# Two norms and the up projection in one block, with the first products behind four input tiles

## The diff under test

Both stages become one block, without the barrier between them. The first product of chunk 0 waits for four tiles of the input instead of for all eight and the barrier, the fifth product moves to stand behind it, and the second waits for tile 7. VectorE forms T[0] after tile 3 and T[1] to T[3] after tile 7. The holding products go from 75 to 45. The remaining edits shift counts of semaphores that the two stages now share.

```diff
+    def sum_early_tiles(self, dve, tiles):
+        made, x, T = self.m.tally("token_sums"), lambda k, h: self.tokens(0, k, h), self.inputs[0][1]
+        dve.wait_ge(*tiles.at(4))
+        dve.tensor_tensor(T[0], x(0, 1), x(0, 0), ALU.subtract).then_inc(made.up(), 1)
+
+    def sum_late_tiles(self, dve, tiles, vacated=None):
+        made, x, T = self.m.tally("token_sums"), lambda k, h: self.tokens(0, k, h), self.inputs[0][1]
+        dve.wait_ge(*tiles.at(KT))
+        dve.wait_ge(*made.at(1))
+        dve.tensor_tensor(T[1], x(1, 1), T[0], ALU.subtract).then_inc(made.up(), 1)
+        if vacated:
+            dve.wait_ge(*vacated)
+        dve.tensor_tensor(T[2], x(1, 1), x(0, 1), ALU.subtract).then_inc(made.up(), 1)
+        dve.wait_ge(*made.at(2))
+        dve.tensor_tensor(T[3], x(1, 0), T[1], ALU.subtract).then_inc(made.up(), 1)
...
+        if tiles and n == 0:
+            pe.wait_ge(*tiles.at(4))
         first()
...
+        if tiles and n == 0:
+            fifth()
+            pe.wait_ge(*tiles.at(KT))
         if n == 0:
             second()
...
-        fifth()
+        if not tiles or n:
+            fifth()
...
-            hold_clock(m, pe, spare, 75)
+        hold_clock(m, pe, spare, 45)
...
-            for k in range(KT + 1):
-                if k < KT:
+        for late in range(2):
+            for k in range(4 * late, 4 * late + 5):
+                if k < 4 * late + 4:
                     dve.wait_ge(*scaled.at(k + 1))
                     dve.scalar_tensor_tensor(m.XT[:, k, :], rows[:, k, :], m.p(first, k), m.XT[:, k, :], ALU.mult, ALU.add).then_inc(kept.up(), 1)
-                if k:
+                if k > 4 * late:
                     if k == 1:
                         dve.wait_ge(*m.tally("second_root").at(1))
                     dve.wait_ge(*kept.at(k))
-                    dve.scalar_tensor_tensor(m.B[0][:, k - 1, :], m.XT[:, k - 1, :], m.p(second, k - 1), norms.r2, ALU.mult, ALU.mult)
-        m.issue_weights(block)
+                    dve.scalar_tensor_tensor(m.B[0][:, k - 1, :], m.XT[:, k - 1, :], m.p(second, k - 1), norms.r2, ALU.mult, ALU.mult).then_inc(normalised.up(), 1)
+            (seven.sum_late_tiles if late else seven.sum_early_tiles)(dve, normalised)
...
     with m.stage() as block:
+        for what in MEANS:
+            m.banks.plan(("mean", what))
         for j in range(n_chunks):
             seven.chunk(("ffn_up", 0, j))
+        two_norms(m, block, seven, m.B[1], "norm_mix_post", "norm_ffn_pre")
...
             for j in range(n_chunks):
-                seven.multiply(pe, j)
+                seven.multiply(pe, j, tiles=m.tally("input_tiles"))
...
-            seven.sum_tokens(dve)
             for j in range(n_chunks):
...
-    yield lambda: two_norms(m, m.B[1], "norm_mix_post", "norm_ffn_pre")
     yield lambda: feed_forward(m)
```

More of the change, by code:

```diff
@@ L668, in sum_weights, with multiply @@
         pool.tensor_tensor(s(2), w(0, 0), w(1, 0), ALU.subtract).then_inc(made.up(), 1)
-    def multiply(self, pe, n, tokens_left=False, pause=None, gap=lambda at: None):
+    def multiply(self, pe, n, tokens_left=False, pause=None, gap=lambda at: None, tiles=None):
         m, bk, T, x = self.m, self.bk, self.inputs[n][1], lambda k, h: self.tokens(n, k, h)
@@ L3366, in second_merge @@
         m.issue_weights(block)
+MEANS = ("residual", "square", "gained", "cross")
 class TwoNorms:
@@ L3405, in early_sums, with two_norms @@
             dve.wait_ge(*step.last())
-def two_norms(m, rows, first, second):
+def two_norms(m, block, seven, rows, first, second):
     bk = m.banks
     norms = TwoNorms(m, rows, first, second)
[L3412 to L3438, removed]
-            hold_clock(m, pe, spare, 75)
[L3441 to L3457, removed]
-            for n, k in enumerate(norms.LATE):
[L3459 to L3486, removed]
-            for k in range(KT + 1):
-                if k < KT:
@@ new lines, in two_norms, with _, whole, by_tiles @@
+    spare = m.spare_bank(*[("mean", what) for what in MEANS])
+    @block.tensor
+    def _(pe):
+        over_d = m.c("ones_over_d")
+        def whole(what, total):
+            pe.wait_ge(*bk.vacant(("mean", what)))
+            pe.matmul(bk.bank(("mean", what))[:, :], over_d, total, start=True, stop=True).then_inc(bk.full_sem(("mean", what)), 1)
+        def by_tiles(what, total, tiles, made):
+            pe.wait_ge(*bk.vacant(("mean", what)))
+            bank = bk.bank(("mean", what))
+            pe.matmul(bank[:, :], over_d, total, start=True, stop=False)
+            for n, k in enumerate(norms.LATE):
+                pe.wait_ge(*m.tally(made).at(n + 1))
+                ins = pe.matmul(bank[:, :], over_d, tiles[:, k, :], start=False, stop=k == KT - 1)
+            ins.then_inc(bk.full_sem(("mean", what)), 1)
+        whole("residual", norms.residual_sum)
+        by_tiles("square", norms.square_sum, m.B[3], "row_squares2")
+        by_tiles("gained", norms.gained_sum, m.B[5], "gained")
+        pe.wait_ge(*m.tally("cross_sums").at(1))
+        whole("cross", norms.cross_sum)
+        hold_clock(m, pe, spare, 45)
@@ new lines, in _ @@
+    @block.scalar
+    def _(act):
+        act.preload_act_table_set("natural_log_exp_and_others")
+        norms.squares(act, norms.LATE, m.B[3])
+        act.wait_ge(*bk.made(("mean", "square")))
+        act.activation(norms.root, bk.bank(("mean", "square"))[:, :], ACT.Ln, bias=m.small[:, CHANNEL_EPS]).then_inc(bk.free_sem(("mean", "square")), 1)
+        act.wait_ge(*bk.read_done(("mean", "square")))
+        act.activation(norms.r1, norms.root, ACT.Exp, scale=-0.5).then_inc(m.tally("first_root").up(), 1)
+        act.wait_ge(*m.tally("second_mean").at(1))
+        act.activation(norms.mean, norms.mean, ACT.Ln, bias=m.small[:, CHANNEL_EPS]).then_inc(m.tally("act_step").up(), 1)
+        act.wait_ge(*m.tally("act_step").last())
+        act.activation(norms.r2, norms.mean, ACT.Exp, scale=-0.5).then_inc(m.tally("second_root").up(), 1)
@@ new lines, in _, with scale @@
+    @block.vector
+    def _(dve):
+        step, scaled, kept, normalised = m.tally("dve_step"), m.tally("scaled_residuals"), m.tally("residual_tiles"), m.tally("input_tiles")
+        norms.crosses(dve, norms.LATE)
+        for n, k in enumerate(norms.LATE):
+            dve.wait_ge(*m.tally("crosses").at(n + 1))
+            ins = dve.tensor_tensor(norms.cross_sum, norms.cross_sum, m.B[4][:, k, :], ALU.add)
+            if k < KT - 1:
+                ins.then_inc(step.up(), 1)
+                dve.wait_ge(*step.last())
+        ins.then_inc(m.tally("cross_sums").up(), 1)
+        def scale(k):
+            dve.tensor_tensor(rows[:, k, :], rows[:, k, :], norms.r1, ALU.mult).then_inc(scaled.up(), 1)
+        dve.wait_ge(*m.tally("first_root").at(1))
+        for k in norms.EARLY:
+            scale(k)
+        mean = norms.mean
+        dve.wait_ge(*bk.made(("mean", "gained")))
+        dve.tensor_tensor(mean, bk.bank(("mean", "gained"))[:, :], norms.r1, ALU.mult).then_inc(bk.free_sem(("mean", "gained")), 1)
+        dve.wait_ge(*bk.read_done(("mean", "gained")))
+        dve.wait_ge(*bk.made(("mean", "cross")))
+        dve.scalar_tensor_tensor(mean, bk.bank(("mean", "cross"))[:, :], 2.0, mean, ALU.mult, ALU.add).then_inc(bk.free_sem(("mean", "cross")), 1)
+        dve.wait_ge(*bk.read_done(("mean", "cross")))
+        dve.tensor_tensor(mean, mean, norms.r1, ALU.mult).then_inc(step.up(), 1)
+        dve.wait_ge(*step.last())
+        dve.wait_ge(*bk.made(("mean", "residual")))
+        dve.tensor_tensor(mean, bk.bank(("mean", "residual"))[:, :], mean, ALU.add).then_inc(bk.free_sem(("mean", "residual")), 1)
+        dve.wait_ge(*bk.read_done(("mean", "residual")))
+        dve.tensor_scalar(mean, mean, 0.0, None, ALU.max).then_inc(m.tally("second_mean").up(), 1)
+        for k in norms.LATE:
+            scale(k)
+        for late in range(2):
+            for k in range(4 * late, 4 * late + 5):
+                if k < 4 * late + 4:
@@ L3702, in late_squares @@
             self.square_late(act, 1, 0)
-            act.wait_ge(*self.squared.at(2))
+            act.wait_ge(*self.squared.at(4 + 2))
             self.gain(act, range(4, 8), 0)
@@ L3709, in late_squares @@
             self.square_late(act, 0, 1)
-            act.wait_ge(*self.squared.at(4))
+            act.wait_ge(*self.squared.at(4 + 4))
             self.gain(act, range(4, 8), 1)
@@ L3726, in mean @@
         for n, p in enumerate((h, 1 - h)):
-            pe.wait_ge(*self.squared.at(2 * h + n + 1))
+            pe.wait_ge(*self.squared.at(4 + 2 * h + n + 1))
             for k in (2 * p, 2 * p + 1):
@@ L3733, in scale @@
         m, part, tiles = self.m, self.half(h), slice(4 * group, 4 * group + 4)
-        dve.wait_ge(*self.gained.at(8 + 4 * h + 4 if group else 4 * h + 4))
+        dve.wait_ge(*self.gained.at(4 + (8 + 4 * h + 4 if group else 4 * h + 4)))
         if group == 0:
@@ L3741, in add @@
         m, part, tiles = self.m, self.half(h), slice(4 * group, 4 * group + 4)
```

(4 more changed lines are left out.)

## What the kernel has to compute

```python
def rms_norm(x, g):
    y = x * lax.rsqrt(jnp.mean(x * x, axis=-1, keepdims=True) + NORM_EPS)
    return y * g

    mixed = (g_rwkv * o_rwkv + g_s5 * o_s5) @ w_out[l]
    x = x + rms_norm(mixed, norm_mix_post[l])
    h = rms_norm(x, norm_ffn_pre[l])
    f = conv_ffn(h, ffn_w_up[l], ffn_conv_w[l], ffn_conv_b[l], ffn_w_down[l])
    x = x + rms_norm(f, norm_ffn_post[l])
```

## Baseline

| | |
|---|---|
| time, median of three runs | 3333.02 us (3331.34 to 3335.48) |
| time of the profiled execution | 3338.32 us |
| its span | 3336.7 us |
| granted TensorE clock, mean | 0.98 |
| TensorE matmul busy | 3176.6 us (95%) |
| VectorE busy | 1555.5 us (47%) |
| GpSimd busy | 923.3 us (28%) |
| issue of the last weight load ahead of the norms (up chunk 1) | 2892.47 us |
| such a load (2048 KB), issue to landing, median | 7.7 us |

### Its profile

The page is one execution under the profiler, slowest core; times in us unless marked ns, Lnnn a source line. Parts: engine busy times, 40 slices in busy tenths (PEclk is TensorE's granted clock), DMA queues, the critical chain, the costliest instruction groups (busy, mean ns, idle before and its releaser), DMA issues. The chain is left out here.

```text
span 3336.7 us, 42510 instructions
## 1 busy us (share of the span) xinstructions
PE 3176.6 (95%) x16668; PEld 2372.5 (71%) x16668; DVE 1555.5 (47%) x2783; ACT 864.2 (26%) x1926; POOL 923.3 (28%) x577
## 2 busy tenths in 40 slices
PE   8999999999999999999999899999979999999998
PEld 7857788864444687688887544447767778788887
DVE  4575523441111465747785311124487652664552
ACT  4364312121111254523341211112321122211101
POOL 4224243420000341221002200013246542254352
PEclk9999999999999999999999999999989899999999
DMA  4261122238898322021333488873111222222221
GB/s 157 101 246 51 51 79 98 76 142 292 325 327 324 145 97 76 29 98 70 114 126 126 184 325 327 324 282 156 48 73 38 86 93 76 76 76 76 101 90 62
DMA packets 55179, 470.95 MB, mean 141 GB/s; under 512 B 5825, under 2 KB 12353, under 8 KB 31553
## 3 DMA queue, kind: packets, MB, share of 16 engines
q1 hardware_dynamic: 31152, 381.09, 31.5%
q0 software_dynamic: 21136, 78.39, 6.0%
q10 hardware_dynamic: 2688, 8.65, 0.7%
HBM read 506.65 MB, written 63.18 MB: 171 GB/s over the span
## 5 line engine op out<-in xcount | busy, mean ns | idle before, releaser
L679 PE MATMUL bank<-B,ring 128*128 128x256 f32 x5072 | 1122.2, 382 | 30.9 <-DVE B L798 9.5
L679 PEld LDWEIGHTS bank<-B,ring 128*128 128x128 f32 x5072 | 969.1, 192 | 174.7 <-issue 41.8
L663 POOL TENSOR_TENSOR ring<-ring 128x1024 f32<-128x1024 f32 (+1 forms) x68 | 163.3, 2401 | 1084.9 <-DMA ring<-in_w_static 574.6
L829 ACT ACTIVATE B<-bank 128x256 f32<-128x256 f32 x512 | 194.8, 384 | 1025.7 <-PE bank L679 1018.6
L2137 PE MATMUL bank<-ring,B 128*128 128x512 f32 x960 | 419.1, 594 | 0.5 <-issue 0.3
L679 PE MATMUL bank<-XT,ring 128*128 128x256 f32 x1472 | 338.0, 384 | 20.6 <-DMA ring<-in_w_static 9.7
L2137 PEld LDWEIGHTS bank<-ring,B 128*128 128x128 f32 x960 | 180.2, 190 | 219.0 <-issue 218.4
L679 PEld LDWEIGHTS bank<-XT,ring 128*128 128x128 f32 x1472 | 282.4, 193 | 63.1 <-issue 14.5
L2212 DVE TENSOR_TENSOR B<-B,bank 128x512 f32<-128x512 f32 x46 | 31.6, 687 | 467.6 <-PE bank L2137 407.1
L2156 PE MATMUL bank<-ring,B 128*128 128x512 f32 x512 | 226.5, 595 | 4.0 <-ACT B L2195 2.5
L792 DVE TENSOR_TENSOR B<-bank,B 128x256 f32<-128x256 f32 x136 | 55.7, 422 | 290.5 <-PE bank L679 289.9
(11 more groups left out here) (550 smaller groups left out, 4096.6 us busy)
## 6 DMA issues: line engine op xcount, KB each, us to landing
ring<-in_w_expert SPq DMA_DIRECT2D x96, 2048.0 KB, 9.0
ring<-in_w_static SPq DMA_DIRECT2D x78, 2048.0 KB, 7.7
B<-in_w_expert SPq DMA_DIRECT2D x42, 2048.0 KB
slots_y<-B POOLq DMA_DIRECT2D x52, 512.0 KB, 27.5
B<-slots_x POOLq DMA_DIRECT2D x44, 512.0 KB
slots_x<-B POOLq DMA_DIRECT2D x23, 512.0 KB, 16.1
ring<-s_tables SPq DMA_DIRECT2D x4, 2048.0 KB, 8.9
s_tables<-tmp POOLq DMA_DIRECT2D x8, 512.0 KB, 4.6
```

The lines of the kernel that those rows point to most:

```text
L663: pool.tensor_tensor(s(0), w(1, 0), w(1, 1), ALU.add).then_inc(made.up(), 1)
L679: ins = pe.matmul(out, left, right, start=start and k == 0, stop=k == count - 1, skip_group_check=not start)
L829: return lambda act, p, h, i, src: act.activation(dest(p, h, i), src, ACT.Copy)
```

## A guess before measuring

VectorE's chain was taken to set the start of the up projection: 16.7 us late less 6.9 gained made 9.8 us later, plus about 1 us for TensorE's clock. Predicted 3343.5 us, range 3337 to 3348.

## Timing with the edit

Change in run time: +0.19%.

| | before | with the change |
|---|---|---|
| median time, 14 runs each | 3330.16 us (3324.53 to 3337.75) | 3336.47 us (3332.09 to 3339.87) |
| ratio, 95% interval | | 1.0019 (1.0012 to 1.0027) |
| profiled execution: time, span | 3338.32, 3336.7 us | 3338.82, 3337.2 us |

The kernel is slower by 6.3 us (by the interval 4.0 to 9.0). The spans of the two traces differ by 0.5 us only, because work that the change doesn't touch took 7.2 us less in the one trace than in the other: the first VectorE operation of the norms starts at 2893.28 us before and at 2886.12 after. So stretches are compared, not times from the span's start.

A forecast was written before the change was run, and what follows sets the result against it.

The forecast's parts named there:

- starting behind input tile 3 gains 6.9 us: Start of the up projection: first product could start at 2914.4 us instead of 2921.26, with nothing given back behind it.
- GpSimd starts its sums with the norms: Barrier gone: GpSimd's sums of chunks 0 and 1 start at about 2893.3 us, each of eight letting one VectorE operation through.
- the chain would be 16.7 us late: VectorE chain before the up projection: scalings end at 2919.6 us, where before the four ended at 2902.94; 16.7 us late.
- The pitch of a pair: VectorE operations taking turns with GpSimd sums: the first eight end near 0.7 + 7 x 2.95 us after 2893.3.
- TensorE's idle time would cost about 1 us by a lower clock: TensorE idles about 13 us before the delayed cross mean and may resume at a lower clock: about 1 us more, estimated.
- the sums might slip into VectorE's own waits: Strongest other side: sums cost VectorE nothing, the 6.9 us come through, 3326.1 us; faster by over 0.2% was given 0.09.

## Looking back

### Why the prediction was right in direction and too high in size

The forecast was a slower kernel at 3343.5 us (range 3337 to 3348), 10.5 us above the 3333.0 then known. Measured were 3336.47 us against 3330.16: slower by 6.3 us, 0.19%, at a time 0.5 us below the range.

The main cause of the slowdown: with the barrier between the norms and the up projection gone, GpSimd's eight weight sums start with the norms instead of after them and take turns with the VectorE chain that decides when the up projection can start. The traces show it: VectorE operations that followed each other every 0.66 us now follow every 2.73 us, one to each sum. The first residual tile is written 14.33 us later, counted from the first operation of the norms, and the early start gives back 6.67 us, so the first product comes 7.66 us later. With four of the sums held back until the last input tile, and so only four beside the chain, it was 6.12 us late and the kernel ran in the time of before (ratio 1.0000, 0.9991 to 1.0009); with seven held back and one beside it the chain was not late at all and the kernel was faster (0.9989, 0.9980 to 0.9998). With all eight beside the chain and the early start taken away the ratio was 1.0036 (1.0022 to 1.0050), and the first product came 14.21 us later than before.

Point by point:

- That starting behind input tile 3 gains 6.9 us: right, 6.67 in the trace. Nothing was given back behind it: from the first product to the end both kernels took 415.44 us.
- That GpSimd starts its sums with the norms, for both chunks, and lets one VectorE operation through per sum: right; eight sums ran back to back from 0.34 us after the first cross product began.
- That the chain would be 16.7 us late: this is the step that failed in size; it was 14.33. The pitch of a pair, one sum and one VectorE operation, was put at 2.95 us without a working; it measured 2.73, as a sum beside a VectorE operation of 512 columns took 2.62 to 2.79 us, only 0.3 to 0.4 more than alone. Over the eight pitches from the first operation of the chain to the ninth that is 1.8 us. Another 0.55 us came back behind them, where VectorE had waited 0.31 and 0.24 us for means that were now ready before it asked; the forecast carried the delay on unchanged.
- That TensorE's idle time would cost about 1 us by a lower clock: the clock did fall, to 0.50 (1.2 GHz) after the idle of 10.15 us, but only the cross mean and holding products ran at it. The mean was ready before VectorE asked for it, and the first product ran at 1.00. With 40 more holding products in the idle time the clock stayed up and the first product came no sooner (35.68 us against 35.64).
- The level: the median of 14 runs of the kernel before is 2.9 us below that of the three runs that the forecast started from. Of the 7.0 us between 3343.5 and 3336.47, 2.9 are this level, 2.8 are the pitch, the waits and the clock (10.5 forecast, 7.7 in the trace), and 1.4 lie between the trace's 7.7 and the 6.3 of the times, within their interval. With the kernel before still at 3333.0 us, 6.3 us more would have been 3339.3, inside the range: the range was missed by the level and the size of the delay together.
- That the sums might slip into VectorE's own waits, giving 3326.1 us: this holds for one sum, whose delay of 2.1 us met the 1.64 us that VectorE had waited for the first root and the short waits for means, and not for eight.

What stays open: that two engines take turns is read from the traces' start times and lengths; why the turns go one to one, and overlap by 0.3 us (2.73 us where 2.35 and 0.66 make 3.01), was not tried. Nor was a kernel with two or three sums beside the chain, or with none. The times of the four experiments, taken from their ratios, lie up to 2.3 us off what their traces give when added up, within their intervals; each trace is one execution.

### What to carry to other kernels

A barrier also holds back engines that have nothing to do with the chain. Before taking one out, list for every engine the first work behind it, and ask what it will then run beside: here eight GpSimd sums, which cost nothing behind the barrier, made a VectorE chain 14.3 us late and the kernel 6.3 us slower. Where such work must be ready early, let in only what fits into the other engine's waits, and check that what is held back is still ready in time; here half of the work early gave no gain, one eighth of it gave 0.11% (interval 0.02 to 0.20).

### What was not expected of the hardware

- With all eight sums beside the chain TensorE idled 2.04 us ahead of the first product and its granted clock stayed at 1.00. With one sum beside the chain it idled 2.55 us behind the first products; the clock was still 1.00 as it went on, and then 0.64 and 0.51 over four microseconds, at a cost of 1.95 us. With 40 more holding products it idled 4.39 us, followed by 0.50 and 0.74, at a cost of 1.46 us. So in the second of these a wait of 2.55 us cost 4.50 us in all. Each is seen in one trace.
- Holding products at the lower clock last longer: 90 matmuls took 11.65 us where TensorE had idled 10.15 us ahead of the cross mean, and 10.21 us where it had been kept busy. A run of them that is counted and not tied to an event ends at another time when the clock ahead of it changes.
